# Moving the projection of values into a pair's own first slots, in the attention of a two-layer encoder

**Profiler page.** How to read it: one execution, slowest core, us unless ns; L and a number is a source line. 1 busy time by engine, 2 the same in 40 slices (tenths; PEclk the granted TensorE clock), 3 DMA queues, 4 the chain that set the end, 5 groups by cost and what they waited for, 6 DMA issues and landing times.

```text
span 2927.6 us, 44713 instructions
## 1 busy us (share of the span) xinstructions
PE 2808.6 (96%) x16880; PEld 1461.5 (50%) x16880; DVE 1889.4 (65%) x2732; ACT 1089.5 (37%) x1797; POOL 1650.7 (56%) x883
## 2 busy tenths in 40 slices
PE   7999998899999999999999999999999999999998
PEld 3566655444444444454444444677764444444443
DVE  5777656386566664444999999677756756665042
ACT  3556666413333310013554333666641333332000
POOL 4677322365666669854438777600016566665884
PEclk9999999999999999999999999999999999999999
DMA  4122231431111144322113222211113211113422
GB/s 145 48 62 69 59 80 29 146 108 68 58 58 58 58 151 144 101 88 76 51 36 142 109 79 93 73 58 43 57 65 109 87 58 58 58 58 115 134 97 101
DMA packets 102989, 240.56 MB, mean 82 GB/s; under 512 B 42448, under 2 KB 42576, under 8 KB 102848
## 3 DMA queue, kind: packets, MB, share of 16 engines
q1 hardware_dynamic: 56352, 204.13, 20.1%
q10 hardware_dynamic: 46496, 34.48, 4.5%
HBM read 185.31 MB, written 31.51 MB: 74 GB/s over the span
## 4 chain that ended last, share of the span: by engine, by line
PE 83%; DVE 6%; ACT 3%; POOL 3%; issue 3%; ACTq 2%; DMA 0%; POOLq 0%; DVEq 0%
PE ps L1413 22%; PE ps L303 18%; PE ps L292 13%; PE ps L2220 6%; PE ps L553 5%; PE ps L327 3%; PE ps L2256 2%; PE ps L559 2%; PE ps L663 2%; PE ps L1740 2%; PE ps L748 2%; PE ps L1784 1%; PE ps L2235 1%; POOL w_hi L262 1%; PE ps L725 1%
## 5 line engine op out<-in xcount | busy, mean ns | idle before, releaser
L262 POOL TENSOR_TENSOR w_hi<-w_stage,ones 128x1024 bf16<-128x1024 f32 x147 | 307.9, 2094 | 341.3 <-PE ps L303 230.2
L265 POOL TENSOR_TENSOR w_lo<-w_stage,w_hi 128x1024 bf16<-128x1024 f32 x147 | 340.9, 2319 | 11.5
L1240 DVE SCALAR_TENSOR_TENSOR x_res<-x_res,ps 128x1024 f32<-128x1024 f32 x32 | 38.9, 1217 | 342.9 <-PE ps L303 342.9
L303 PE MATMUL ps<-w_hi,hid_hi 128*128 128x512 bf16 x704 | 209.5, 379 | 5.0 <-DVE x_res L1240 4.1
L303 PE MATMUL ps<-w_hi,hid_lo 128*128 128x512 bf16 x704 | 209.4, 379 | 0.0
L303 PE MATMUL ps<-w_lo,hid_hi 128*128 128x512 bf16 x704 | 209.2, 379 | 0.0
L2220 PE MATMUL ps<-lat_hi,q_now 128*128 128x512 bf16 (+3 forms) x768 | 197.7, 326 | 0.0
L1202 ACT ACTIVATE ln_rstd<-ln_rstd 128x1 f32<-128x1 f32 x32 | 6.5, 203 | 512.5 <-DVE ln_rstd L1249 512.5
L292 PE MATMUL ps<-xt_hi,w_hi 128*128 128x512 bf16 x608 | 180.8, 379 | 2.5 <-DVE score L1899 2.5
L292 PE MATMUL ps<-xt_lo,w_hi 128*128 128x512 bf16 x608 | 180.9, 379 | 0.0
L292 PE MATMUL ps<-xt_hi,w_lo 128*128 128x512 bf16 x608 | 180.8, 379 | 0.0
(11 more groups left out here) (291 smaller groups left out, 7776.6 us busy)
## 6 DMA issues: line engine op xcount, KB each, us to landing
w_stage<-in_l_up SPq DMA_DIRECT2D x88, 512.0 KB, 3.3
w_stage<-in_l_down SPq DMA_DIRECT2D x88, 512.0 KB, 3.3
w_stage<-in_l_o SPq DMA_DIRECT2D x32, 512.0 KB, 3.7
w_stage<-in_l_q SPq DMA_DIRECT2D x32, 512.0 KB, 5.2
q_split<-q_out SPq DMA_DIRECT2D x32, 512.0 KB, 2.6
q_now<-q_split SPq DMA_DIRECT2D x16, 1024.0 KB, 4.9
w_stage<-in_l_qkv SPq DMA_DIRECT2D x24, 512.0 KB, 3.3
x_spilled<-x_res ACTq DMA_DIRECT2D x16, 512.0 KB, 2.6
```

Of the source, the lines that this page charges most:

```text
L262: pool.tensor_tensor(w_hi[slot][:, 0:cols], w_stage[slot][:, 0:cols], ones[:, 0:1].to_broadcast([P, cols]), ALU.mult).then_inc(w_cast[slot ...
L265: pool.tensor_tensor(w_lo[slot][:, 0:cols], w_stage[slot][:, 0:cols], w_hi[slot][:, 0:cols], ALU.subtract).then_inc(w_split[slot], 1)
L303: mm = pe.matmul(ps[:, bank + h, :], a[:, k, rows], w[slot][:, h * HALF:(h + 1) * HALF], start=(k == 0 and m == 0), stop=(k == tiles - 1 a ...
```

**Starting point.**

- time, median of 3 runs: 2926.17 us (2924.12 to 2926.76)
- time of the profiled execution: 2929.35 us
- its span: 2927.6 us
- TensorE (PE) busy: 2808.6 us, 96%
- VectorE (DVE) busy: 1889.4 us, 65%
- GpSimd (POOL) busy: 1650.7 us, 56%
- ScalarE (ACT) busy: 1089.5 us, 37%
- first scores of pair 0 read by ScalarE: at 65.46 us
- the same of pairs 1 and 2: at 125.70 and 186.12 us
- last part of pair 7 written by ScalarE: at 552.29 us

**Reference program.**

```python
def mixer_sb_fox(x, w_in, b_f, w_o):
    h = x @ w_in
    ...
    qa, ka, va = [p.reshape(b, s, N_HEADS_SB, HEAD_DIM) for p in parts[:3]]
    qb, kb, vb = [p.reshape(b, s, N_HEADS_FOX, HEAD_DIM) for p in parts[3:6]]
    ...
    return jnp.concatenate([oa, ob], axis=-1) @ w_o

# one block of 128 queries, stick-breaking
z = jnp.einsum('bqhd,bshd->bhqs', qb.astype(F32), kf) * scale
log_stay = jnp.where(mask, jax.nn.log_sigmoid(-z), 0.0)
after = lax.cumsum(log_stay, axis=3, reverse=True) - log_stay
w = jnp.where(mask, jnp.exp(jax.nn.log_sigmoid(z) + after), 0.0)
return jnp.einsum('bhqs,bshd->bqhd', w, vf)
# forgetting attention: softmax of z + (cum_q - cum_k), then the same product
```

**Modification.** The halves of queries and keys of the next pair go to slots 4 to 12, and those of the values to slots 0 to 3 of the pair that uses them; slots 13 to 15 have none. Ahead of pair 0 only its four halves of queries and keys are projected. Pair 7, which had no projection, now has that of its own values. The transfers of the first head's queries and keys are issued in slot 14, not 11; those of the values in slots 5 and 6, not 1 and 6. GpSimd's splits of weights come one or two steps later.

```diff
-        half_slots = [(0, 1), (2, 3, 4), (5, 6, 7), (8, 9), (10, 11, 12), (13, 14, 15)]
+        half_slots = [(4, 5), (6, 7), (8, 9, 10), (11, 12), (0, 1), (2, 3)]
...
-            return 2 + e if isinstance(pair, int) and pair == 0 else 4
+            return 2 + e if isinstance(pair, int) and pair == 0 and e < 4 else 4
...
-            first = isinstance(pair, int) and pair == 0
+            first = isinstance(pair, int) and pair == 0 and e < 4
...
-        def proj_slot(pe, slot, pair):
+        def proj_pair(e, pair):
+
+            return pair if e >= 4 else pair + 1
+
+        def proj_slot(pe, slot, pair, project):
             for e, slots in enumerate(half_slots):
-                if slot in slots:
+                if slot in slots and (project or e >= 4):
                     at, of = slots.index(slot), len(slots)
-                    proj_half(pe, e, pair, range((8 * at + of - 1) // of, (8 * at + 8 + of - 1) // of))
-
-        def proj_ends(slot, pair, project, first):
-
-            if slot == 0 and not first:
-                return [(5, pair)]
-            return [(e, pair + 1) for e, slots in enumerate(half_slots) if project and slots[-1] + 1 == slot]
+                    proj_half(pe, e, proj_pair(e, pair), range((8 * at + of - 1) // of, (8 * at + 8 + of - 1) // of))
+
+        def proj_ends(slot, pair, project):
+
+            return [(e, proj_pair(e, pair)) for e, slots in enumerate(half_slots)
+                    if (project or e >= 4) and slots[-1] + 1 == slot]
...
                 if prev is None and kind_then and t == 0:
-                    pe.wait_ge(s_pjl, 6)
+                    pe.wait_ge(s_pjl, 4)
...
-                if kind and prev:
-                    if slot == 0:
-                        make_current_qk(act, 1, pair)
-                    elif slot == 1:
-                        make_current_v(act, 0, pair)
-                    elif slot == 6:
-                        make_current_v(act, 1, pair)
-                if project and slot == 11:
+                if kind and prev and slot == 0:
+                    make_current_qk(act, 1, pair)
+                if kind and slot in (5, 6):
+                    make_current_v(act, slot - 5, pair)
+                if project and slot == 14:
                     make_current_qk(act, 0, pair + 1)
...
-                if t == 2:
+                if t == 3:
                     split_qkv_hi(pool, 2, pair + 1)
-                elif t == 3:
+                elif t == 4:
                     split_qkv_lo(pool, 2, pair + 1)
-                elif t in (6, 11):
-                    split_qkv_hi(pool, t // 11, pair + 2)
-                elif t in (7, 12):
-                    split_qkv_lo(pool, t // 12, pair + 2)
+                elif t in (8, 12):
+                    split_qkv_hi(pool, t // 12, pair + 2)
+                elif t in (9, 13):
+                    split_qkv_lo(pool, t // 13, pair + 2)
...
         def heads_tensor(pe):
-            for e in range(6):
+            for e in range(4):
                 proj_half(pe, e, 0, range(8))
...
-            for e in range(4, 6):
-                proj_evac_hi(act, e, 0)
-            for hh in range(2):
-                make_current_v(act, hh, 0)
...
         def heads_vector(dve):
-            for e in range(6):
+            for e in range(4):
                 proj_evac_lo(dve, e, 0)
```

More of the change, by code:

```diff
@@ L729, in pair_tensor @@
                     mm.then_inc(s_qk, 1)
-                    if project and not opens_half(slot):
-                        proj_slot(pe, slot, pair + 1)
+                    if not opens_half(slot):
+                        proj_slot(pe, slot, pair, project)
                 for part, cuts in enumerate((((0, 3), (0, 1)), ((3, TB), (1, TB // 2)))):
@@ L761, in pair_tensor @@
                     turning.turn(pe, p, t, s_wfox, STEPS * (p - N_SB // 2) + t + 1)
-                if kind and project and opens_half(slot):
-                    proj_slot(pe, slot, pair + 1)
+                if kind and opens_half(slot):
+                    proj_slot(pe, slot, pair, project)
         def mix_views(group, pair):
@@ L775, in pair_scalar @@
                 t, n = slot, (query_block(slot) + 1) * P
-                for e, p in proj_ends(slot, pair, project, prev is None) if kind else ():
+                for e, p in proj_ends(slot, pair, project) if kind else ():
                     proj_evac_hi(act, e, p)
@@ L803, in pair_scalar @@
                     load_cum(act, 1, pair)
-                if project and slot == 11 and (kind == "fox" or isinstance(pair, int) and pair == N_SB // 2 - 1):
+                if project and slot == 14 and (kind == "fox" or isinstance(pair, int) and pair == N_SB // 2 - 1):
                     if kind == "sb":
```

**After the run.** Slower: a run takes 1.9% more time than it did.

The changed kernel took 2981.57 us (2979.57 to 2983.34), the kernel before 2926.47 us beside it: ratio 1.0188, 95% interval 1.0176 to 1.0200. It is 55 us slower. Layer 0's attention accounts for all but a few us of it: TensorE begins the output projection at 594.15 us instead of 543.56, 50.6 us later, and the whole span is 50.2 us longer (2977.8 against 2927.6).

The account below looks back on a forecast made before the run. It took TensorE to bound the kernel where the change acts. Start -5.4, last pair +5 and pairs 0 to 6 +10 summed to about +10 us: 2936 us, 8 times in 10 between 2918 and 2953.

Parts of the forecast that it names:

- net loss of about 2 us in each of pairs 0 to 6: Pairs 0 to 6: about 2 us lost a pair, 14 us in seven, some 4 us back, net loss 10 us.
- the clock: Idle stretches before slot 0 could lower the granted clock and cost more; no size was given.
- The start, 5.4 us saved: Before pair 0: without value copies and four value transfers, ScalarE's first sigmoid starts some 5.4 us sooner.
- The last pair, 5 us lost: Last pair: it gets 10.7 us of new values projection, of which perhaps half hides; loss 5 us.
- The stall between slot 14 and slot 0, put at 5.5 us of idle: Pairs 0 to 6: transfers hold ScalarE about 3.9 us in slot 14, little TensorE work left; 5.5 us idle.
- The expected wait for the transfers' landing in slot 0: Slot 0 needs the moved transfers of queries and keys to land; counted within the 5.5 us of idle.
- The set-off against today's idle of 3 to 4 us at slot 11: Idle of 3 to 4 us a pair today, some 3 us put in slot 11, set against the new 5.5 us.
- Some 4 us of it comes back where TensorE now waits for VectorE in slots 2 to 7.: Slots 2 to 7, pairs 0 to 6: moved work partly fills TensorE's waits, returning some 4 of 14 us.

Follow-up runs that it names:

- old grouping, shifted fill: Changed kernel with the earlier kernel's slot grouping, filled by the pair's own second values half, then the next pair's queries, keys and first values half: 2933.30 us.

**Why the prediction was wrong.**

It was right that the kernel would get slower, and wrong in size: 10 us and at most 2953 were forecast, 55 us and 2981.57 measured.

The main cause: TensorE's transposes use two PSUM banks in turn and wait until ScalarE and VectorE have emptied one. A piece of projection in front of them in the same slot fills that wait; without it they wait bare, with TensorE idle. The change left slots 13 to 15 without projection, and it let halves open at slots 4, 6 and 11, where the projection comes only behind the transposes. With the grouping of slots put back as before (0-1, 2-4, 5-7, 8-9, 10-12, 13-15), and the late transfers, the late splits and half of the values in their own pair left as changed, the kernel took 2933.3 us: 48 of the 55 us are the pattern of the slots.

The step that failed is the net loss of about 2 us in each of pairs 0 to 6, 10 us in seven pairs after all set-offs. It was 51.2 us. Two terms were missing from that sum: the new bare waits in slots 4, 6 and 11, for which the sum has nothing, 2.8 us in a stick-breaking pair and 4.9 us in a forgetting pair; and the clock, which was named and priced at nothing, 14.1 us in the seven pairs. In a forgetting pair the idle of slots 13 to 15 was larger too, 6.9 us instead of 5.5.

- **The start, 5.4 us saved.** Right, and undersized: ScalarE reads the first scores at 57.24 instead of 65.46 us, 8.2 us sooner, since it waits neither for the values nor issues their transfers first. TensorE now waits 9.5 us there for the landing of the first queries and keys.
- **The last pair, 5 us lost.** Right in kind and half again as much: 52.70 instead of 45.06 us, 7.6 us of the 10.7 us that it got.
- **The stall between slot 14 and slot 0, put at 5.5 us of idle.** The size was near, the mechanism only in part, so the size was partly luck. TensorE waits 1.3 and 3.5 us in slots 14 and 15 of a stick-breaking pair, and 0.8, 1.3 and 4.8 us in slots 13 to 15 of a forgetting pair. With the six transfers issued by SyncE instead, so that ScalarE isn't stopped, the kernel took 2962.3 us, 19 us less, and only slot 15's wait shrank, to 1.4 and 1.2 us. The rest is the bare waiting of the transposes. The expected wait for the transfers' landing in slot 0 did not appear in pairs 1 to 7 of either kernel.
- **The set-off against today's idle of 3 to 4 us at slot 11.** The kernel before did have waits of that sum, 3.3 us in a stick-breaking pair and 3.7 to 4.8 us in a forgetting pair, and they went, all but 0.8 us in slot 13 of a forgetting pair. But in a stick-breaking pair none of it lay at slot 11: 1.6 and 1.7 us lay in slots 5 and 13, which opened a half. Moved elsewhere, the opening slots have their waits again, in 4, 6 and 11. Only a forgetting pair had 2.1 to 2.4 us, in slot 12, and these came from the transfers of slot 11: with the transfers alone moved to slot 14 in the kernel before, they were gone, and it took 2916.2 us, 11 us less.
- **"Some 4 us of it comes back where TensorE now waits for VectorE in slots 2 to 7."** Nothing came back in sum. The 5.4 us of projection put there lengthened these slots by 5.0 us in a stick-breaking pair and by 7.0 us in a forgetting pair, where the one wait of 0.8 us in slot 5 gave place to 1.2 and 1.3 us in slots 4 and 6. A sum of waits over a whole stage says nothing of the slots that the work is moved to.
- **The clock, named as a risk and priced at nothing.** After the idle stretch of slots 14 and 15 the granted clock is 0.50 (1.2 of 2.4 GHz), and the 512-column scores of slot 0 take 0.63 us, not 0.38. TensorE's busy time in pair 2 grows from 57.1 to 59.7 us with the same work; over pairs 0 to 6 it grew by 14.1 us (402.2 to 416.3) of the 51.2 us that they lost. Pairs 4 and 6 had no part in that, as they ran at a mean clock of 0.95 before the change already. Twelve useless matmuls in slot 15 of each pair, some 18 us of work at the full clock, made the kernel 12 us faster (2969.9). The Trainium skill ("TensorE: Matmul & The Clock Gate", What's actually happening) puts it so: "the default state is throttled, and activity releases the throttle". The trace agrees.
- **GpSimd's later splits, not in the forecast at all.** With late transfers and late splits in the kernel before, 2933.7 us, against 2916.2 with the transfers alone; each beside its own runs of the kernel before, the splits cost 15 us. In the changed kernel TensorE waits for GpSimd only once, 3.4 us in pair 0, so they seem hidden behind the other waits; no run shows it.

The sums of both kinds of pair close. Pair 5: 11.8 us of waits after the change against 4.8 before, and 2.5 us of slower clock, make 9.5 us, which is what it lost; of the 11.8 us, 4.9 are in slots 4, 6 and 11 and 6.9 in 13 to 15. Pair 2: 7.6 us against 3.3, and 2.6 us of clock, make 6.9 us; of the 7.6 us, 2.8 are in slots 4, 6 and 11 and 4.8 in 14 and 15.

What stays open: how the 48 us divide exactly between the empty slots and the opening ones. With one half of the values put back into slots 13 to 15, and slot 3 left empty for it, the kernel took 2957.9 us, 24 us less than the changed one. The keys halves regrouped so that slot 10 opens one and not slot 11 gave no gain in sum (2984.7 us), though the wait of slot 11 was gone from every pair: the 3.4 us won in each forgetting pair were met by about as much lost in each stick-breaking one (3.2 us in pair 2), where TensorE now waited up to 3.9 us for GpSimd. The old grouping also puts one values half ahead of pair 0 and only one in pair 7; by the traces, the later start of 3.5 us (60.78 against 57.24) is about made up by a shorter pair 7.

**What to carry to other kernels.**

Filler work for TensorE has a place, not only an amount: in this kernel it belongs ahead of the transposes that wait for a bank, in every slot. Before moving it, list the single waits by slot, where it is taken from and where it goes, and not their total: work put where nothing waits is paid in full, and the place that it leaves uncovers a wait and perhaps half the clock. When a change moves several things, try them one by one: here the late transfers were worth 11 us by themselves, the late splits on top of them cost 15, and the new grouping of the slots another 48.

**What was not expected of the hardware.**

Issuing six transfers takes ScalarE's queue 3.9 us (180.50 to 184.43), some 0.6 us for each of them. The instructions ahead of them still run beside the first microsecond of it, and ScalarE then stands idle for 2.9 us.

GpSimd's product of one and the same size took 2.08 us in one kernel (128x896, changed kernel, pair 2) and 4.18 us in another (same pair, old grouping, shifted fill). In both a scan of VectorE, of the same size too, starts while the product runs. In the changed kernel it starts 1.16 us after the product, and the scan is the longer one:

```profile
236.50 2.08 POOL L888 TENSOR_TENSOR prob<-take,prob 128x896 f32<-128x896 f32 x1 [2.40 <-DVE prob L867]
237.66 2.54 DVE L867 TENSOR_TENSOR_SCAN prob<-stay,ones 128x767 f32<-128x767 f32 x1
```

In the other it starts 0.56 us after the product, and the product is the longer one:

```profile
229.47 4.18 POOL L890 TENSOR_TENSOR prob<-take,prob 128x896 f32<-128x896 f32 x1 [3.43 <-DVE prob L869]
230.03 1.74 DVE L869 TENSOR_TENSOR_SCAN prob<-stay,ones 128x767 f32<-128x767 f32 x1
233.61 3.31 POOL L883 TENSOR_TENSOR w_lo<-w_stage,w_hi 128x1024 bf16<-128x1024 f32 x1
```

The Trainium skill ("SBUF — State Buffer", SBUF: two separate sides) describes a port pair that VectorE with two SBUF inputs and GpSimd hold in turn, the one that starts first for its whole instruction while the other is blocked. That one of the two is lengthened each time fits it. That the first to start keeps the pair fits the changed kernel only, as the starts stand in the profile, whose spans on GpSimd are rough. No run here took the scan away to show it. It may be a part of why the late splits cost what they do. The split in step 9 stands right behind this product, which took 4.2 us in each stick-breaking pair looked at (1 to 3) of the three kernels where TensorE then waited for GpSimd in slot 13, and 2.1 us in those of the changed kernel, where it didn't.
